# Post-block norms with the means as columns and the factors spread by products into PSUM

### What does this kernel compute?

```python
def rmsnorm(x, g):
    xf = x.astype(jnp.float32)
    y = xf * lax.rsqrt(jnp.mean(xf * xf, axis=-1, keepdims=True) + RMS_EPS)
    return (y * g.astype(jnp.float32)).astype(x.dtype)

for li in range(DEPTH):                       # DEPTH = 2
    g = W['norm_g'][li]
    xn = rmsnorm(h, g[0])
    mix, nst = ...                            # mixer: mix_even or mix_odd
    h = h + rmsnorm(mix, g[1])
    f = jnp.square(jax.nn.relu(rmsnorm(h, g[2]) @ W['ffn_up'][li])) @ W['ffn_down'][li]
    h = h + rmsnorm(f, g[3])
    h = h + jax.nn.sigmoid(h @ W['ple_gate'][li]) * (p[li] @ W['ple_proj'][li])
```

### What was edited?

The four post-block norms lose the 128x520 root and reciprocal. The products for the means are turned round: a block of 128 tokens of the squares is now the stationary operand, and one column of the 1/1024 matrix the moving one, so that the means stand as columns, one token per row, 128x6 in bank 4. The six blocks begin at tokens 0, 128, 132, 260, 388 and 392, so each half has its last four-token remainder covered by an overlapping block. Root and reciprocal run on 128x6. Six further products, each with one column of the factors broadcast as the stationary operand and columns of the identity as the moving one, spread the factors over all rows into banks 2 and 3, where VectorE reads them in the residual step. The prenorms keep the old form.

```diff
+        TOKENS = [HALF * hf + t for hf in range(2) for t in (0, P, HALF - P)]
+        AFTER = [GEMMS[name][1] for name in ("up0a", "gate0", "up1a", "gate1")]
+        rinv = ps[:, 2:4, 0:HALF]
+
         def pe_postnorm(pe, n):
-            for first, sums, w in [(True, ss, (s_ss, 7 * n + 7)), (False, sqr[1], (s_sq, 8 * n + 8))]:
-                pe.wait_ge(*w)
-                for hf in range(2):
-                    mm = pe.matmul(ps[:, 4 + hf, 0:HALF], C("mean_d"), sums[:, hf * HALF:(hf + 1) * HALF],
-                                   start=first, stop=not first)
+            pe.wait_ge(s_ss, 7 * n + 7)
+            pe.wait_ge(s_sq, 8 * n + 8)
+            for c, t in enumerate(TOKENS):
+                for first, sums in [(True, ss), (False, sqr[1])]:
+                    mm = pe.matmul(ps[:, 4, c:c + 1], sums[:, t:t + P], C("mean_d", 0, 1), start=first, stop=not first)
             mm.then_inc(s_st, 1)
+            pe.wait_ge(s_bank, AFTER[n] + 2)
+            pe.wait_ge(s_rb, 2 * n + 2)
+            for hf in range(2):
+                for c, at, first in [(0, 0, 0), (1, P, 0), (2, 2 * P, P - 4)]:
+                    mm = pe.matmul(ps[:, 2 + hf, at:at + P - first], rb[:, 3 * hf + c:3 * hf + c + 1].to_broadcast([P, P]),
+                                   C("ident", first, P - first), start=True, stop=True)
+            mm.then_inc(s_sp, 1)
...
+        def act_postnorm_rms(act, n):
+            act.wait_ge(s_st, 2 * n + 2)
+            act.wait_ge(s_rb, 2 * n + 1)
+            nc.scalar.activation(rt[:, 0:6], ps[:, 4, 0:6], ACT.Sqrt, bias=RMS_EPS).then_inc(s_rt, 1)
+
+        def dve_postnorm_rinv(dve, n):
+            dve.wait_ge(s_rt, 2 * n + 2)
+            nc.vector.reciprocal(rb[:, 0:6], rt[:, 0:6]).then_inc(s_rb, 1)
...
+            dve.wait_ge(s_sp, n + 1)
             for kt in range(KD):
                 if split and kt >= 2:
                     low(kt - 2)
-                nc.vector.scalar_tensor_tensor(tmp[0], out[:, kt, :], V("norm_g", gain * 8 + kt), rb,
+                nc.vector.scalar_tensor_tensor(two(tmp[0]), two(out[:, kt, :]), V("norm_g", gain * 8 + kt), rinv,
                                                ALU.mult, ALU.mult).then_inc(s_res, 1)
...
-            act_rms(act, 1)
+            act_postnorm_rms(act, 0)
...
-            dve_rinv(dve, 1)
+            dve_postnorm_rinv(dve, 0)
...
```

More of the change, by code:

```diff
@@ L288, in program @@
         s_ss = sem("square_summed")
+        s_sp = sem("postnorm_factor_spread")
         s_h = sem("h_ready")
@@ L2580, in _ @@
             act_ffn(act, 0, hb[1])
-            act_rms(act, 3)
+            act_postnorm_rms(act, 1)
             act_ple(act, 0, hb[1], True)
@@ L2591, in _ @@
                 act_high(act, FFN_CHUNKS[1], c, 0, (s_tile, GEMMS["up1a"][1]))
-            act_rms(act, 5)
+            act_postnorm_rms(act, 2)
             act_prenorm(act, 3, hb[1], 6, lambda kt: (s_h, 16 + kt + 1), xh)
@@ L2595, in _ @@
             act_ffn(act, 1, hb[0])
-            act_rms(act, 7)
+            act_postnorm_rms(act, 3)
             act_ple(act, 1, hb[0], False)
@@ L2626, in _ @@
             dve_ffn(dve, 0, hb[1])
-            dve_rinv(dve, 3)
+            dve_postnorm_rinv(dve, 1)
             dve_residual(dve, 1, hb[1], hb[0], 3, (0, None))
@@ L2639, in _ @@
                 dve_low(dve, FFN_CHUNKS[1], c)
-            dve_rinv(dve, 5)
+            dve_postnorm_rinv(dve, 2)
             dve_residual(dve, 2, hb[0], hb[1], 5, (1, 6))
@@ L2643, in _ @@
             dve_ffn(dve, 1, hb[0])
-            dve_rinv(dve, 7)
+            dve_postnorm_rinv(dve, 3)
             dve_residual(dve, 3, hb[0], hb[1], 7, (1, None))
```

### What did one profiled run look like?

How to read it: one execution, slowest core, us unless ns; L and a number is a source line. 1 busy time by engine, 2 the same in 40 slices (tenths; PEclk the granted TensorE clock), 3 DMA queues, 4 the chain that set the end, 5 groups by cost and what they waited for, 6 DMA issues and landing times.

```text
span 2098.1 us, 39757 instructions
## 1 busy us (share of the span) xinstructions
PE 1951.8 (93%) x16915; PEld 1802.0 (86%) x16915; DVE 993.3 (47%) x1480; ACT 669.3 (32%) x915; POOL 68.9 (3%) x70
## 2 busy tenths in 40 slices
PE   7988889899598999999999989999999799999999
PEld 6967777788287999999899976666999799999988
DVE  5637674465605432342356655556632643244244
ACT  4222322333114332332252123335432432233232
POOL 0000001100010000000000000000001000000000
PEclk9989995799589999999999999999999999999999
DMA  5312111000320233323313224544333133322231
GB/s 191 91 40 81 41 33 43 2 3 3 120 94 31 91 92 94 93 91 91 100 61 121 90 100 181 191 183 159 111 91 91 54 94 93 90 91 90 90 100 62
DMA packets 44758, 187.14 MB, mean 89 GB/s; under 512 B 5480, under 2 KB 5992, under 8 KB 39272
## 3 DMA queue, kind: packets, MB, share of 16 engines
q1 hardware_dynamic: 44648, 185.53, 26.9%
HBM read 160.48 MB, written 25.03 MB: 88 GB/s over the span
## 4 chain that ended last, share of the span: by engine, by line
PE 87%; DVE 9%; ACT 2%; issue 2%; DMA 0%; DVEq 0%; SPq 0%; ACTq 0%; POOL 0%; POOLq 0%
PE ps L2189 53%; PE ps L2075 7%; PE ps L1732 3%; PE ps L333 3%; PE ps L744 3%; PE ps L2346 2%; PE ps L2140 1%; DVE h_a L1963 1%; PE ps L2150 1%; PE ps L2134 1%; PE ps L1757 1%; PE ps L351 1%; PE ps L1718 1%; PE ps L2130 1%; PE ps L2087 1%
## 5 line engine op out<-in xcount | busy, mean ns | idle before, releaser
L2180 DVE TENSOR_TENSOR w_low<-slot,w_high 128x1024 fp32r<-128x1024 f32 x240 | 293.6, 1224 | 488.7 <-ACT w_high L2176 488.7
L2176 ACT ACTIVATE w_high<-slot 128x1024 fp32r<-128x1024 f32 x240 | 254.1, 1060 | 758.8 <-PE ps L2189 685.8
L2189 PE MATMUL ps<-x_high,w_high 128*128 128x260 f32 x1600 | 327.4, 286 | 6.3 <-issue 4.8
L2189 PE MATMUL ps<-x_high,w_low 128*128 128x260 f32 x1600 | 322.6, 283 | 0.0
L2189 PE MATMUL ps<-x_low,w_high 128*128 128x260 f32 x1600 | 322.2, 283 | 0.0
L2189 PE MATMUL ps<-hidden_high,w_high 128*128 128x260 f32 x1536 | 310.9, 283 | 0.1
L2189 PE MATMUL ps<-hidden_high,w_low 128*128 128x260 f32 x1536 | 309.6, 283 | 0.0
L2189 PE MATMUL ps<-hidden_low,w_high 128*128 128x260 f32 x1536 | 309.0, 283 | 0.0
L2189 PEld LDWEIGHTS ps<-x_high,w_high 128*128 128x128 f32 x1600 | 249.0, 189 | 9.2 <-issue 7.6
L2189 PEld LDWEIGHTS ps<-x_high,w_low 128*128 128x128 f32 x1600 | 246.9, 189 | 0.0
L2189 PEld LDWEIGHTS ps<-x_low,w_high 128*128 128x128 f32 x1600 | 246.4, 189 | 0.0
(11 more groups left out here) (553 smaller groups left out, 2609.6 us busy)
## 6 DMA issues: line engine op xcount, KB each, us to landing
slot<-in_w SPq DMA_DIRECT2D x240, 512.0 KB, 3.8
h_a<-in_rst SPq DMA_DIRECT2D x16, 1024.0 KB, 5.0
out_rst_o<-h_a SPq DMA_DIRECT2D x16, 1024.0 KB, 3.9
slot<-in_w SPq DMA_DIRECT2D x2, 2048.0 KB, 8.6
h_a<-in_x SPq DMA_DIRECT2D x4, 520.0 KB, 5.4
h_a<-in_x SPq DMA_DIRECT2D x1, 2080.0 KB, 8.0
out_y<-h_a SPq DMA_DIRECT2D x8, 260.0 KB
con<-in_con SPq DMA_DIRECT2D x1, 2062.0 KB, 16.0
```

The costliest lines, as they stand in the source:

```text
L2176: nc.scalar.activation(wh[c % 2], raw[c % 4], ACT.Copy).then_inc(s_wh, 1)
L2180: nc.vector.tensor_tensor(wl[c % 2], raw[c % 4], wh[c % 2].bitcast(F32), ALU.subtract).then_inc(s_wl, 1)
L2189: mm = pe.matmul(ps[:, 2 * par + hf, 0:HALF], w[c % 2][:, at], y(kt, hf), start=(start and kt == 0 and w is wh and y is x), stop=(stop and ...
```

### What were the times without the change?

| what | value |
|---|---|
| median of three runs | 2099.27 us |
| the profiled execution, its own time | 2099.91 us |
| its span in the profile | 2098.1 us |
| TensorE busy (matmul) | 1951.8 us, 93% |
| VectorE busy | 993.3 us, 47% |
| ScalarE busy | 669.3 us, 32% |
| chain that ended last, share of TensorE, VectorE, ScalarE | 87%, 9%, 2% |
| the reciprocal of the norms (L376), 8 in all, in the chain 3.41 us at 649.16 and 3.41 us at 1638.69 | 3.40 us each |
| the root of the norms (L372), 8 in all | 0.60 us each |
| granted TensorE clock, mean of the span | 0.952 |
| granted TensorE clock in the slice from 315 to 367 us (tenths) | 5 |

### What happened to the run time?

The kernel now needs 0.53% more time.

The changed kernel is slower: 2112.89 us median of four runs (2109.82 to 2115.32) against 2100.32 us for the kernel before, timed with it on one chip; the ratio is 1.0053, 95% interval 1.0034 to 1.0071.

The account below looks back on a forecast made before the run. It took the serial chain through ScalarE and VectorE, for which TensorE waits around each post-block norm, as the bound. 4.1 us lost after the MLPs minus 3.7 gained after the output projections gave +0.4: 2099.7 us, range 2096.3 to 2104.0.

Parts of the forecast that it names:

- the gain is at the norms after the output projections: After both output projections, the 3.40 us reciprocal becomes 1.7 us: 1.7 to 2.0 us gained, twice, about 3.7 us.
- the loss after the MLPs: After both MLPs, 4.3 us of new work precedes the projections, 2.3 us later, 0.25 absorbed: 2.05 us lost, twice, 4.1 us.
- TensorE's queue and not VectorE decides after the MLPs: After both MLPs, TensorE's queue of projections sets the time, though VectorE's residual step comes about 0.8 us earlier.
- the means after the output projections cost nothing: After the output projections, 24 mean passes started at 645.4 end at 647.8, before the weight split ends at 649.2.
- 0.2 us each for the short root and reciprocal: At the post-block norms, the 128x6 root and the 128x6 reciprocal were estimated at 0.2 us each.
- every new pass was priced at full clock: At all four norms, 24 mean passes at 0.09 us each took 2.2 us, plus 0.2 us to drain.
- the spread at 1.5 us: After the output projections, 12 passes of 128 columns at 0.153 us with drains: 1.8 us, or 1.5 with one drain.
- VectorE's first residual step: After the MLPs, it was to come about 0.8 us earlier than its 2034.67 before.
- The rival that I named: TensorE's clock falls before the projections after both MLPs, 2 to 3 us more each, 2105 us; slower had chance 0.18.

### Why was the prediction wrong?

The forecast was 2099.7 us, 0.4 us more than before; the changed kernel took 2112.89 us, 12.57 us more.

**The main cause.** After the two MLPs the old reciprocal was hidden: TensorE started the per-layer-input projections 1.93 us after the first mean pass on the last square, while VectorE was still in its 3.40 us. The change put the root, the reciprocal and 36 short TensorE passes (24 for the means, 12 for the spread) in front of the projections, where there had been four mean passes and the root, and they ran at half clock: after the second MLP 5.25 us for the means, 0.6 us for root and reciprocal, 2.55 us for the spread, 8.39 us in all. The stretches of the program with these two norms grew by 6.79 and 5.55 us, 12.3 us together. The spans of the two profiled executions differ by 12.2 us; that this is nearly the same is chance, since 1.33 us gained at the other two norms and 1.19 us more in unchanged code cancel. With the old form put back after the MLPs alone, the kernel took 2101.73 us against 2101.31 us, ratio 0.9997 (0.9979 to 1.0016).

**What was right.** That the gain is at the norms after the output projections and the loss after the MLPs; that TensorE's queue and not VectorE decides after the MLPs; that the means after the output projections cost nothing, being done before the weight split ends; and 0.2 us each for the short root and reciprocal (0.18).

**The step that failed: every new pass was priced at full clock.** I took a one-column pass at 0.09 us and the spread at 1.5 us, or 1.4 us after the MLPs.

- After the MLPs this gave 2.4 us for the means, 0.5 us for root and reciprocal and 1.4 us for the spread, 4.3 us in front of the projections, and a loss of 2.05 us per place. Measured were 5.25, 0.6 and 2.55 us, 8.39 in all, and losses of 6.79 and 5.55 us. The means took 0.22 us a pass (5.25 / 24) and not 0.09. With TensorE kept busy in its idle time the means after the second MLP ran at 1.00 and took 2.64 us, near the forecast, so nearly all of that term's error is the clock; the two stretches became 2.34 and 2.52 us shorter than with the change alone, and the whole kernel took 2107.4 us. The rest of the loss is the passes themselves and the low clock left in the spread: with half of the mean passes moved ahead of the last square, and the clock still low, the kernel took 2108.24 us. VectorE's first residual step, forecast 0.8 us earlier, came 3.3 us later after the second MLP, counted from the first mean pass on the last square.
- After the output projections it gave 1.7 to 2.0 us gained per place, measured 0.36 and 0.97. The spread took 2.69 and 2.54 us at granted clocks of 0.50 and 0.53, although only 8 of its 12 passes have 128 columns (4 have 4 columns). At the 0.115 us per pass that the means had at 1.00, 12 passes would be an estimated 1.4 us, so it was the speed and not the count. Of the 0.97 us about 0.4 us is not the reciprocal but the shorter root, which the forecast put at nothing there.

**A misread row lay under the price.** I halved 0.181 us, the mean of older one-column passes, because the slice of 52 us that holds them has half clock on average. Those passes alone, in the trace of before:

```profile
332.30:334.50 2.20, 2.07 (x20) 2.19 (x20) 1.00 0.02 5
335.00:344.00 9.00, 8.98 (x43) 8.89 (x42) 0.50 0.56 236
```

The first 20 ran at 1.00 (0.10 us each), 43 later ones at 0.50 (0.21 us each), so 0.181 us was a mixture. The half-clock price stood in that row, 0.21 us against the 0.22 us that the means took. Even at full clock the means' one-column pass took 0.115 us (2.75 us of weight loads for 24). The Trainium skill, "TensorE: Matmul & The Clock Gate", "LDWEIGHTS (loading the stationary operand)", puts a load of P columns at about P / 1.2 ns, which gives an estimate of 107 ns for 128. The passes at 1.00 agree nearly, those at 0.50 don't, and the measurement decides.

**The rival that I named had the clock right and the place wrong.** I let the clock fall at the projections, for 2 to 3 us more per place and 2105 us. But the first projections after both MLPs ran at 0.50 before the change already, and their first 40 passes did not grow by 2 us: 10.71 us against 10.42 after the first MLP, 9.60 against 10.59 after the second. The clock fell earlier and doubled the new passes. That 2 to 3 us is near the 2.34 and 2.52 us that came back when TensorE was kept busy in its idle time is luck.

### What carries over to other kernels?

A long operation of another engine costs only what the busiest engine waits for it; before replacing it by products, ask at each place whether that engine has work meanwhile. Here the same change gained 0.4 to 1.0 us where TensorE waited for the result, and lost 5.5 to 6.8 us where it had projections to do. Price short passes that stand between waits at the lower clock and by their stationary operand, not by their columns: at 0.50 a pass took 0.22 us with one column and 0.21 us on average in the spread (2.55 / 12). Read the clock of a row from a window over that row, not from a slice that also holds other work.

### What did the runs show of the hardware?

- One fp32 pass of one column with a fresh 128x128 stationary operand took 0.115 us at a granted clock of 1.00 and 0.22 us at 0.50.
- After 2.81 us of such passes at 1.00 and 1.20 us of waiting, the spread of the norm after the first output projection ran at 0.50 throughout.
- VectorE's reciprocal took 3.40 us for 128x520 and 0.18 us for 128x6, which is (3.40 - 0.18) / 514 = 6.3 ns more per column. The residual's multiply read its factor from PSUM in 0.75 us and from SBUF in 0.76 us.
